# Recurrence of the RWKV-7 layer: running inverse in the other partition half, cut and left products alternating over four array quarters, initial matrix by VectorE

## The chip, the cores and the metric

The kernel runs on one core of one Trainium2 chip. The metric is the device time of one launch in microseconds (us), given as the median of several runs. TensorE (PE) multiplies matrices, VectorE (DVE), ScalarE (ACT) and GpSimd (POOL) work elementwise, and SyncE (SP) starts most transfers. A matmul appears in the trace as a weight load (PEld) and the matmul proper (PE).

## The reference, cut to what matters

Two transformer blocks run one after the other on 512 tokens of width 1024, in fp32. The first has attention and a mixture of 32 experts; the second contains an RWKV-7 recurrence with 12 heads of 64 channels, and that is where the change lies. Per head the reference steps through the tokens:

```python
def step(state, inp):
    r_t, w_t, k_t, v_t, kk_t, a_t = inp
    sa = -jnp.einsum('bhvk,bhk->bhv', state, kk_t)
    state = (state * w_t[:, :, None, :]
             + sa[..., None] * (kk_t * a_t)[:, :, None, :]
             + v_t[..., None] * k_t[:, :, None, :])
    y = jnp.einsum('bhvk,bhk->bhv', state, r_t)
    return state, y
```

Over a chunk of 64 tokens the answers `sa` depend on each other through a lower triangular 64x64 matrix. The kernel computes them for all tokens of a chunk at once with the inverse of one plus that matrix, one inverse per head and chunk.

## The kernel before, in words

`recurrence` (from L2228) handles four tiles `t` of 128 tokens. A tile has two chunks of 64 tokens, one in partitions 0 to 63 and one in 64 to 127, and 12 heads, so 24 inverses. Matrices of 64x64 use a quarter of the 128x128 array: the half of the rows is given by the partitions of the operands, the half of the columns by the partitions of the result.

Per tile, PE first makes products over tokens (`over_tokens`, L2380): `A`, its transpose `AT`, then eight transposes `tok` (L2507), then `BK`, `RB`, `RK`, and from them `BV` (L2520). ACT copies `A`, `tok` and `BV` out of PSUM (L2576), DVE masks the others (L2766, L2767, L2772). POOL makes the masked parts `Em` of `A` (`cut`, L2656) and the initial matrix `X` from `A` (L2668, L2670). `X` is the running inverse, `XT` its transpose, begun by DVE (L2766, L2767).

Then come five levels `l` (2x2 blocks of width 2, 4, 8, 16, 32) for four groups `g` of three heads each. A group's step has a *cut product* U = Em^T XT (`cut_product`, L2390; matmuls at L2400, six calls with 64 columns), copied by ACT to `U`, and, two groups later in PE's order, its *joined products* (L2411; matmuls at L2408): U^T X for the left half of each block, not at the last level, and X^T U for the right half, six calls of 32 columns each. DVE subtracts the first from `X` (L2790) and the second from `XT` (L2794). The cut product of the next level waits for that `XT`. All of these use the same partition half for operands and result, so two of the four quarters of the array. The order of the groups is written out by hand:

```python
for i in range(LV * G + 2):
    if i < LV * G:
        cut_product(t, i // G, i % G)
    if i >= 2:
        joined_products(t, (i - 2) // G, (i - 2) % G)
        if (i - 2) % G == G - 1:
            after_level(t, (i - 2) // G)
```

`after_level` does work of the tile before at the end of each level: `answers` (L2432, DVE L2699), `states` (L2443 and L2445, DVE L2704 and L2705) and `outputs` (L2455, L2457, L2464). For tiles 2 and 3 DVE also has the group norm of two tiles before (`variances` L2724, `scales` L2729 and L2730, `gates` L2738 and L2742, `low_parts` L2748). After the levels PE makes `H` (L2545) and `GT` (L2552).

Products whose result ACT takes go round banks 0 to 3 of PSUM, those that DVE takes round banks 4 to 7, in the order of the tables `a_no` and `d_no`; a product waits until the one four places ahead of it is taken.

Of the kernel before, what the change touches and what calls it, by code (L numbers as in the profile page):

```python
# [11 lines left out]

# [19 lines left out]
NT = S // P  # L32
# [2195 lines left out]
def recurrence(m, st, R, K, V, KA, B, wend, pg, bonus, y, room, split):  # L2228
# [30 lines left out]
    def placed(kbytes, *shape):  # L2259
# [21 lines left out]
    loaded, spilled, a_filled, a_freed, d_filled, d_freed, started, joined, step, centred, squared, varied, rooted, scaled, gated, rounded, \  # L2281
        parted = stage_signals(
            m, "tables_loaded", "bonus_loaded", "act_filled", "act_freed", "dve_filled", "dve_freed", "inverse_started", "level_cut", "rwkv_step",
# [19 lines left out]
    for t in range(NT + 1):  # L2303
        if t < NT:
            for par in range(2):
                number(a_no, "A", t, par)
                number(d_no, "AT", t, par)
            for i in range(4):
                for h in range(2):
                    number(a_no, "tok", t, i, h)  # L2310
            for kind in ("BK", "RB", "RK"):
                for par in range(2):
                    number(d_no, kind, t, par)
            for h in range(2):
                number(a_no, "BV", t, h)
# [34 lines left out]
    with nc.Block() as block:  # L2350
# [12 lines left out]
        def _(pe):  # L2363
# [16 lines left out]
            def over_tokens(banks, left, right, t, filled):  # L2380

                for j in range(RT):
                    for par, r in enumerate(side):
                        for c, rows in enumerate(side):
                            s = slice(t * P + c * HD, t * P + c * HD + HD)
                            last = T.matmul(banks[par][rows, j * HD:(j + 1) * HD], left[r, j, s], right[r, j, s], start=True, stop=True)
                        if j == RT - 1:
                            last.then_inc(filled.sem, 1)

            def cut_product(t, l, g):  # L2390

                pe.wait_ge(joined.sem, cuts(t, l, g // 2))
                if l == 0:
                    pe.wait_ge(d_freed.sem, d_done("AT", t, g // 2))
                else:
                    pe.wait_ge(d_freed.sem, d_done("XT", t, l - 1, g))
                bank = act_bank("U", t, l, g)
                for q in range(3):
                    for rows in side:
                        last = T.matmul(bank[rows, q * HD:(q + 1) * HD], Em[rows, l % 2, 3 * g + q, :], XT[rows, 3 * g + q, :],  # L2400
                                        start=True, stop=True)
                last.then_inc(a_filled.sem, 1)

            def half_columns(bank, left, right, g, l, s):
                for q in range(3):
                    for rows in side:
                        out = bank[rows, q * 32:(q + 1) * 32].rearrange("p (b w) -> p b w", w=2 << l)
                        last = T.matmul(out, left[rows, 3 * g + q, :], sided(right[rows, 3 * g + q, :], l, s), start=True, stop=True)  # L2408
                return last

            def joined_products(t, l, g):  # L2411

                pe.wait_ge(a_freed.sem, a_done("U", t, l, g))
                if l == 0:
                    pe.wait_ge(started.sem, started.at(2 * (2 * t + g // 2) + 2))
                if l < LV - 1:
                    half_columns(dve_bank("X", t, l, g), U, X, g, l, 0).then_inc(d_filled.sem, 1)
                half_columns(dve_bank("XT", t, l, g), X, U, g, l, 1).then_inc(d_filled.sem, 1)
# [81 lines left out]
            for t in range(NT):  # L2500
                over_tokens([act_bank("A", t, par) for par in range(2)], KA, B, t, a_filled)
                over_tokens([dve_bank("AT", t, par) for par in range(2)], B, KA, t, d_filled)
                for i, z in enumerate((KA, B, K, V)):
# [23 lines left out]
                for i in range(LV * G + 2):  # L2527
                    if i < LV * G:
                        cut_product(t, i // G, i % G)
                    if i >= 2:  # L2530
                        joined_products(t, (i - 2) // G, (i - 2) % G)
# [116 lines left out]
        def _(pool):  # L2648
# [10 lines left out]
            for t in range(NT):  # L2659
                for par in range(2):  # L2660
# [3 lines left out]
                    if t > 0:  # L2664

                        pool.wait_ge(d_filled.sem, d_filled.at(d_no["XT", t - 1, LV - 1, G - 1] + 1))
                    n = 2 * (2 * t + par)
                    Q.tensor_tensor(heads(X, par), heads(Am, par), six(levels[:, 0, :]), ALU.mult).then_inc(started.sem, 1)  # L2668
                    pool.wait_ge(started.sem, started.at(n + 1))
                    Q.tensor_tensor(heads(X, par), six(eye), heads(X, par), ALU.subtract).then_inc(started.sem, 1)  # L2670
# [5 lines left out]
        def _(dve):  # L2676
# [87 lines left out]
            for t in range(NT):  # L2764
                for par in range(2):
                    step_(Z.tensor_tensor(heads(XT, par), as6(bank("AT", t, par)), six(level1t), ALU.mult))  # L2766
                    Z.tensor_tensor(heads(XT, par), six(eye), heads(XT, par), ALU.subtract).then_inc(d_freed.sem, 1)  # L2767
                if t >= 2:
# [6 lines left out]
                for l in range(LV):  # L2775
# [4 lines left out]
                    for g in range(G):  # L2780
                        if l < LV - 1:
# [3 lines left out]
                            if l == 0:  # L2785
                                dve.wait_ge(started.sem, started.at(2 * (2 * t + g // 2) + 2))
                            else:
                                dve.wait_ge(d_freed.sem, d_done("X", t, l - 1, g))
# [22 lines left out]
    started.end(4 * NT), joined.end(2 * LV * NT), centred.end(NT), squared.end(NT), varied.end(NT), rooted.end(NT), scaled.end(NT)  # L2811
# [1049 lines left out]
```

## Time and profile before

| | us |
|---|---|
| time of the kernel, median of 3 runs (2830.67 to 2839.41) | 2833.32 |
| span of the profiled execution | 2832.6 |
| PE busy in that span | 2640.4 |
| DVE busy | 1879.9 |
| ACT busy | 1436.6 |
| POOL busy | 631.2 |

The page gives no time of the profiled execution other than its span, which is 0.7 us under the median of the runs. The recurrence's first product starts at 2046.1 us of the span, its levels begin at 2061.9, and the last right product of the fourth tile starts at 2211.7. PE is the busiest engine of the kernel as a whole, and in this stretch too. Busy time of PE is the union of pipelined matmuls: one of them takes about 0.22 us from start to end while the next may start 15 to 30 ns later, so a pause shorter than that leaves PE busy.

### The profile page before, as it was taken

The page shows a single profiled execution, that of the slowest core. Times are in us where ns is not written, and L with a number is a line of the kernel's source. Part 1 is how long each engine was busy: PE and PEld are TensorE (multiplying, and loading weights), DVE is VectorE, ACT ScalarE, POOL GpSimd, SP SyncE. Part 2 cuts the span into 40 slices and gives each one's busy share as a digit, 9 for nine tenths or more (in the row PEclk, how much of TensorE's full clock was granted, in tenths as well). Part 3 has the DMA queues.
Part 4 walks back from the last instruction along what each step waited for, and adds up shares of the span by engine and source line. Part 5 has one row for each costly group of instructions (what it writes and reads, how often), then busy time and mean ns, then how long its engine had stood idle before and what let it go on. Part 6 is the DMA issues. An engine that isn't in the chain of part 4 may idle for free. (4 is left out here: it accounts for less than half of the span.)

```text
span 2832.6 us, 44702 instructions
## 1 busy us (share of the span) xinstructions
PE 2640.4 (93%) x18058; PEld 2161.4 (76%) x18058; DVE 1879.9 (66%) x1858; ACT 1436.6 (51%) x1523; POOL 631.2 (22%) x247
## 2 busy tenths in 40 slices
PE   8989987999999999999999889888699799899998
PEld 6769775888888888888888658666498677888887
DVE  5575247899999999999999754448746433422234
ACT  4344334777777777777777542335334222522222
POOL 0002003244444444444444220000043000000000
PEclk9989997999999999999999989889899899999999
DMA  5344225899999999999999843421000223122221
GB/s 205 118 154 137 83 87 203 324 385 384 384 384 381 384 382 384 381 382 383 384 382 381 307 168 118 169 84 41 20 32 4 101 102 116 57 96 99 95 91 43
DMA packets 112279, 595.89 MB, mean 210 GB/s; under 512 B 12144, under 2 KB 13936, under 8 KB 65200
## 3 DMA queue, kind: packets, MB, share of 16 engines
q1 hardware_dynamic: 95200, 538.74, 48.6%
q0 software_dynamic: 7056, 25.69, 3.0%
q10 hardware_dynamic: 9888, 29.50, 2.7%
q8 instruction: 104, 1.70, 0.2%
q14 instruction: 31, 0.25, 0.0%
HBM read 568.72 MB, written 25.17 MB: 210 GB/s over the span
## 5 line engine op out<-in xcount | busy, mean ns | idle before, releaser
L1324 DVE TENSOR_TENSOR weights_low<-weight_ring,weights_high 128x2048 fp32r<-128x2048 f32 x384 | 865.3, 2285 | 56.8 <-ACT weights_high L1270 56.8
L1270 ACT CAST weights_high<-weight_ring 128x2048 fp32r<-128x2048 f32 x384 | 726.6, 1909 | 181.3 <-PE psum L1179 147.2
L1139 POOL TENSOR_SCALAR rank_onehot<-iota,members 128x128 bf16<-128x128 f32 x132 | 444.4, 3377 | 1.0 <-issue 0.2
L351 DVE TENSOR_TENSOR w_low<-weight_ring,w_high 128x2048 fp32r<-128x2048 f32 (+1 forms) x92 | 213.4, 2321 | 322.3 <-ACT w_high L346 322.0
L346 ACT CAST w_high<-weight_ring 128x2048 fp32r<-128x2048 f32 (+1 forms) x88 | 166.5, 1892 | 278.5 <-PE psum L379 143.8
L1179 PE MATMUL psum<-weights_high,expert_x_high 128*128 128x512 f32 x1024 | 278.7, 394 | 2.8 <-DVE expert_x_low L1328 2.8
L1179 PE MATMUL psum<-weights_low,expert_x_high 128*128 128x512 f32 x1024 | 275.4, 391 | 0.0
L1179 PE MATMUL psum<-weights_high,expert_x_low 128*128 128x512 f32 x1024 | 274.3, 390 | 0.0
L1133 POOL DMA_INDIRECT expert_x<-hidden,index x33 | 89.7, 2718 | 774.5 <-DVE index L1319 591.9
L1179 PEld LDWEIGHTS psum<-weights_low,expert_x_high 128*128 128x128 f32 x1024 | 193.3, 189 | 40.6
L1179 PEld LDWEIGHTS psum<-weights_high,expert_x_low 128*128 128x128 f32 x1024 | 193.0, 188 | 40.3
L1179 PEld LDWEIGHTS psum<-weights_high,expert_x_high 128*128 128x128 f32 x1024 | 190.8, 189 | 41.1 <-DVE expert_x_low L1328 3.2
L1202 PE MATMUL psum<-weights_high,expert_h_high 128*128 128x512 f32 x512 | 165.2, 404 | 4.1 <-DVE expert_h_low L1332 4.1
L379 PE MATMUL psum<-mix_hT_high,w_high 128*128 128x512 f32 x384 | 157.7, 411 | 6.5 <-PEq L1915 3.5
L1202 PE MATMUL psum<-weights_low,expert_h_high 128*128 128x512 f32 x512 | 159.6, 393 | 0.0
L1202 PE MATMUL psum<-weights_high,expert_h_low 128*128 128x512 f32 x512 | 158.6, 391 | 0.0
L382 PE MATMUL psum<-mix_hT_low,w_high 128*128 128x512 f32 x384 | 150.9, 393 | 0.0
L383 PE MATMUL psum<-mix_hT_high,w_low 128*128 128x512 f32 x384 | 150.8, 393 | 0.0
L2656 POOL TENSOR_TENSOR weight_ring<-weight_ring,X 128x384 f32<-128x384 f32 x40 | 40.6, 1021 | 493.5 <-DMA X<-in_consts 406.5
L379 PE MATMUL psum<-ffn_x_high,w_high 128*128 128x512 f32 x352 | 138.1, 392 | 3.8 <-PEq L3104 3.8
L382 PE MATMUL psum<-ffn_x_low,w_high 128*128 128x512 f32 x352 | 137.9, 392 | 0.0
L383 PE MATMUL psum<-ffn_x_high,w_low 128*128 128x512 f32 x352 | 137.9, 392 | 0.0
(548 smaller groups left out, 4958.0 us busy)
## 6 DMA issues: line engine op xcount, KB each, us to landing
weight_ring<-in_w_gu SPq DMA_DIRECT2D x256, 1024.0 KB, 8.9
weight_ring<-in_w_down SPq DMA_DIRECT2D x128, 1024.0 KB, 8.9
weight_ring<-in_w_in SPq DMA_DIRECT2D x35, 1024.0 KB, 5.3
weight_ring<-in_w_ada SPq DMA_DIRECT2D x24, 1024.0 KB, 4.8
weight_ring<-in_w_ffn_in SPq DMA_DIRECT2D x22, 1024.0 KB, 4.8
expert_table<-expert_y ACTq DMA_DIRECT2D x32, 512.0 KB, 9.3
weight_ring<-in_w_ffn_out SPq DMA_DIRECT2D x11, 1024.0 KB, 4.8
weight_ring<-in_w_out SPq DMA_DIRECT2D x8, 1024.0 KB, 4.8
```

Of the source, the lines that this page charges most:

```text
L346: self.m.nc.scalar.copy(high, w).then_inc(self.rounded.sem, 1)
L351: self.m.nc.vector.tensor_tensor(low, w, high.bitcast(F32), ALU.subtract).then_inc(self.ready.sem, 1)
L379: ins = m.nc.tensor.matmul(out, w[0][:, k, c], x[0][:, k, 0:n], start=(k == 0), stop=False)
L382: m.nc.tensor.matmul(out, w[0][:, k, c], x[1][:, k, 0:n], start=False, stop=False)
L383: ins = m.nc.tensor.matmul(out, w[1][:, k, c], x[0][:, k, 0:n], start=False, stop=(k == ktiles - 1))
L1133: nc.gpsimd.indirect_dma_start(x[:, :], None, hidden, bass.IndirectOffsetOnAxis(ap=ix[:, 0:1], axis=0)).then_inc(gathered.sem, 16)
L1139: last = nc.gpsimd.tensor_scalar(oc[:, t, :], iota[:, :], members[:, t, e], None, ALU.is_equal)
L1179: ins = T.matmul(ps[c][:, :], xs, w[:, c * 512:(c + 1) * 512], start=(k == 0 and i == 0), stop=False)
L1202: ins = T.matmul(ps[4 + c][:, :], xs, w[:, k * D + c * 512:k * D + (c + 1) * 512], start=(q == 0 and k == 0 and i == 0), stop=(q == DNN - ...
L1270: nc.scalar.copy(high[:, n % 4, :], slot(n)).then_inc(rounded.sem, 1)
L1324: V.tensor_tensor(low[:, n % 4, :], slot(n), high[:, n % 4, :].bitcast(F32), ALU.subtract).then_inc(ready.sem, 1)
L2656: Q.tensor_tensor(heads(Em[:, l % 2, :, :], par), heads(Am, par), six(levels[:, l + 1, :]), ALU.mult).then_inc(joined.sem, 1)
```

## The change

`X` and `U` now lie in the other partition half from their chunk: the cut product of the chunk in half c writes half 1-c, the left product reads `U` and `X` there and writes the same half, and the right product writes back to half c (`turned`). The cut product and the left product thus use different quarters, and the new `cuts_and_lefts` issues their calls in turn, one of the cut of group i and one of the left product of group i-2; the right product follows by itself.

Because `X` must begin in the other half, PE makes a third product over tokens, `A0`, with the halves of the result swapped, and DVE makes `X` from it with the two operations per half of the heads that POOL did before; they stand after those for `XT`. `A0` takes two more places in the round of DVE's banks, ahead of `BK`. POOL keeps `Em` alone, and the signal between it and PE and DVE (`inverse_started`) goes.

```diff
@@
             for par in range(2):
                 number(a_no, "A", t, par)
                 number(d_no, "AT", t, par)
+            for par in range(2):
+                number(d_no, "A0", t, par)
@@
-            def over_tokens(banks, left, right, t, filled):
+            def over_tokens(banks, left, right, t, filled, places=side):
...
-                        for c, rows in enumerate(side):
+                        for c, rows in enumerate(places):
@@
                 bank = act_bank("U", t, l, g)
                 for q in range(3):
-                    for rows in side:
-                        last = T.matmul(bank[rows, q * HD:(q + 1) * HD], Em[rows, l % 2, 3 * g + q, :], XT[rows, 3 * g + q, :],
-                                        start=True, stop=True)
-                last.then_inc(a_filled.sem, 1)
-
-            def half_columns(bank, left, right, g, l, s):
+                    for c in range(2):
+                        yield T.matmul(bank[side[1 - c], q * HD:(q + 1) * HD], Em[side[c], l % 2, 3 * g + q, :], XT[side[c], 3 * g + q, :],
+                                       start=True, stop=True)
+
+            def half_columns(bank, left, right, g, l, s, turned):
+
                 for q in range(3):
-                    for rows in side:
-                        out = bank[rows, q * 32:(q + 1) * 32].rearrange("p (b w) -> p b w", w=2 << l)
-                        last = T.matmul(out, left[rows, 3 * g + q, :], sided(right[rows, 3 * g + q, :], l, s), start=True, stop=True)
-                return last
-
-            def joined_products(t, l, g):
+                    for c in range(2):
+                        out = bank[side[1 - c if turned else c], q * 32:(q + 1) * 32].rearrange("p (b w) -> p b w", w=2 << l)
+                        yield T.matmul(out, left[side[c], 3 * g + q, :], sided(right[side[c], 3 * g + q, :], l, s), start=True, stop=True)
+
+            def left_products(t, l, g):
 
                 pe.wait_ge(a_freed.sem, a_done("U", t, l, g))
                 if l == 0:
-                    pe.wait_ge(started.sem, started.at(2 * (2 * t + g // 2) + 2))
+                    pe.wait_ge(d_freed.sem, d_done("A0", t, g // 2))
                 if l < LV - 1:
-                    half_columns(dve_bank("X", t, l, g), U, X, g, l, 0).then_inc(d_filled.sem, 1)
-                half_columns(dve_bank("XT", t, l, g), X, U, g, l, 1).then_inc(d_filled.sem, 1)
+                    yield from half_columns(dve_bank("X", t, l, g), U, X, g, l, 0, False)
+
+            def cuts_and_lefts(cut, left):
+
+                last = {}
+                for pair in itertools.zip_longest(cut_product(*cut) if cut else (), left_products(*left) if left else ()):
+                    for i, ins in enumerate(pair):
+                        last[i] = ins or last.get(i)
+                if last.get(0):
+                    last[0].then_inc(a_filled.sem, 1)
+                if last.get(1):
+                    last[1].then_inc(d_filled.sem, 1)
+
+            def right_products(t, l, g):
+
+                for last in half_columns(dve_bank("XT", t, l, g), X, U, g, l, 1, True):
+                    pass
+                last.then_inc(d_filled.sem, 1)
@@
                 over_tokens([dve_bank("AT", t, par) for par in range(2)], B, KA, t, d_filled)
+                over_tokens([dve_bank("A0", t, par) for par in range(2)], KA, B, t, d_filled, side[::-1])
@@
-                    if i < LV * G:
-                        cut_product(t, i // G, i % G)
+                    cuts_and_lefts((t, i // G, i % G) if i < LV * G else None, (t, (i - 2) // G, (i - 2) % G) if i >= 2 else None)
                     if i >= 2:
-                        joined_products(t, (i - 2) // G, (i - 2) % G)
+                        right_products(t, (i - 2) // G, (i - 2) % G)
@@
                     cut(t, 0, par)
-                    if t > 0:
-
-                        pool.wait_ge(d_filled.sem, d_filled.at(d_no["XT", t - 1, LV - 1, G - 1] + 1))
-                    n = 2 * (2 * t + par)
-                    Q.tensor_tensor(heads(X, par), heads(Am, par), six(levels[:, 0, :]), ALU.mult).then_inc(started.sem, 1)
-                    pool.wait_ge(started.sem, started.at(n + 1))
-                    Q.tensor_tensor(heads(X, par), six(eye), heads(X, par), ALU.subtract).then_inc(started.sem, 1)
@@
+                for par in range(2):
+                    step_(Z.tensor_tensor(heads(X, par), as6(bank("A0", t, par)), six(levels[:, 0, :]), ALU.mult))
+                    Z.tensor_tensor(heads(X, par), six(eye), heads(X, par), ALU.subtract).then_inc(d_freed.sem, 1)
```

PE inside the levels, one group's step. Before (L2400 are the cut product's calls, L2408 those of the left and then of the right product):

```order
L2400 MATMUL psum<-weight_ring 64x64 [waits act_freed,dve_freed,level_cut]
L2400 MATMUL psum<-weight_ring 64x64 x5
L2408 MATMUL psum<-weight_ring 64x32 [waits dve_freed,act_freed]
L2408 MATMUL psum<-weight_ring 64x32 x5
L2408 MATMUL psum<-weight_ring 64x32 [waits dve_freed]
L2408 MATMUL psum<-weight_ring 64x32 x5
```

In the changed kernel (L2403 the cut, L2411 left and right), where the second pair stands five times in a row:

```order
L2403 MATMUL psum<-weight_ring 64x64 [waits act_freed,dve_freed,level_cut]
L2411 MATMUL psum<-weight_ring 64x32 [waits dve_freed,act_freed]
L2403 MATMUL psum<-weight_ring 64x64
L2411 MATMUL psum<-weight_ring 64x32
...
L2411 MATMUL psum<-weight_ring 64x32 [waits dve_freed]
L2411 MATMUL psum<-weight_ring 64x32 x5
```

The same 18 calls stand in a step, with the same waits; the first twelve alternate between the two products.

DVE at the start of the third tile (t = 2). Before:

```order
L2766 TENSOR_TENSOR weight_ring<-psum,X 128x384 [waits dve_filled]
L2767 TENSOR_TENSOR weight_ring<-X,weight_ring 128x384 [waits rwkv_step]
L2724 TENSOR_REDUCE y_stats<-X 128x12 [waits y_squared]
L2725 TENSOR_SCALAR y_stats<-y_stats 128x12 [waits rwkv_step]
L2772 TENSOR_TENSOR weight_ring<-psum,X 128x384 [waits dve_filled] x2
```

In the changed kernel (L2777 and L2778 make `XT`, L2780 and L2781 make `X`, L2786 masks `BK`):

```order
L2777 TENSOR_TENSOR weight_ring<-psum,X 128x384 [waits dve_filled]
L2778 TENSOR_TENSOR weight_ring<-X,weight_ring 128x384 [waits rwkv_step]
L2780 TENSOR_TENSOR weight_ring<-psum,X 128x384 [waits dve_filled]
L2781 TENSOR_TENSOR weight_ring<-X,weight_ring 128x384 [waits rwkv_step]
L2735 TENSOR_REDUCE y_stats<-X 128x12 [waits y_squared]
L2736 TENSOR_SCALAR y_stats<-y_stats 128x12 [waits rwkv_step]
L2786 TENSOR_TENSOR weight_ring<-psum,X 128x384 [waits dve_filled] x2
```

Each pair of `XT` and of `X` stands twice, so four operations come between those for `XT` and the norm's and `BK`'s.

## Rows read from the trace of the kernel before

**Rows 1.** Head of the page.
```profile
span 2832.6 us, 44702 instructions
```

**Rows 2.** Windows: us; busy (count) PE, PEld, DVE, ACT, POOL; clock, DMA, GB/s.
```profile
2063.80:2083.80 20.00, 19.29 (x622) 18.76 (x622) 7.06 (x33) 6.05 (x19) 5.99 (x6) 1.00 0.02 5
2091.80:2129.45 37.65, 35.56 (x1254) 34.70 (x1253) 18.53 (x56) 10.88 (x31) 12.22 (x13) 1.00 0.02 5
2129.45:2174.00 44.55, 41.29 (x1379) 39.69 (x1380) 26.01 (x67) 17.49 (x48) 15.02 (x14) 1.00 0.02 4
```

**Rows 3.** Groups by line and form: count, busy us, mean ns, idle before.
```profile
L2408 PE MATMUL psum<-weight_ring 64*64 64x32 f32 x1728 | 65.2, 217 | 1.7 <-ACT weight_ring L2576 1.2 <-issue 0.2 <-DVE weight_ring L2794 0.2
```

**Rows 4.** Timeline of PE: start, duration, matmuls; four quarters (L2386), then two levels' steps.
```profile
2095.38 0.93 PE L2386 MATMUL psum<-rwkv_r,rwkv_k 64*64 64x64 f32 x48 [0.50 <-DVE weight_ring L2772]
...
2068.36 0.85 PE L2408 MATMUL psum<-weight_ring 64*64 64x32 f32 x24
...
2069.41 0.85 PE L2408 MATMUL psum<-weight_ring 64*64 64x32 f32 x24
```

**Rows 5.** Timeline of PE: two pauses that no semaphore explains.
```profile
2067.84 0.31 PE L2408 MATMUL psum<-weight_ring 64*64 64x32 f32 x5 [0.20 <-issue]
...
2129.54 0.33 PE L2552 MATMUL psum<-weight_ring,recurrence_room 64*64 64x64 f32 x5 [1.47 <-issue]
```

**Rows 6.** DMA queues in 2063.8 to 2083.8: packets, MB, share.
```profile
q8 instruction: 5, 0.08, 1.6%
```

**Rows 7.** Windows cut at the starts and ends of code packets (GB/s above 15).
```profile
2063.84:2065.46 1.62, 1.61 (x56) 1.62 (x56) 0.00 (x0) 0.96 (x3) 0.68 (x1) 1.00 0.00 0
2065.46:2066.45 0.99, 0.99 (x42) 0.99 (x38) 0.42 (x2) 0.32 (x1) 0.59 (x2) 1.00 0.06 17
2066.45:2067.84 1.39, 1.20 (x42) 1.14 (x39) 0.42 (x2) 0.32 (x2) 0.73 (x1) 1.00 0.00 0
...
2125.28:2127.20 1.92, 1.92 (x86) 1.92 (x88) 1.05 (x3) 0.78 (x2) 0.00 (x0) 1.00 0.00 0
2127.20:2128.18 0.98, 0.87 (x51) 0.73 (x47) 0.95 (x2) 0.63 (x2) 0.00 (x0) 1.00 0.06 17
2128.18:2129.53 1.35, 0.00 (x0) 0.00 (x0) 1.11 (x2) 0.00 (x0) 0.00 (x0) 1.00 0.00 0
...
2170.90:2174.08 3.18, 2.82 (x139) 2.68 (x133) 1.81 (x3) 1.44 (x3) 0.00 (x0) 1.00 0.03 8
```

**Rows 8.** Timeline: DVE after a right product, and PE's start after DVE's last subtraction.
```profile
2069.30 0.25 DVE L2790 TENSOR_TENSOR weight_ring<-weight_ring,psum 128x96 f32<-128x96 f32 x1 [0.63 <-PE psum L2408]
2069.48 0.25 DVE L2794 TENSOR_TENSOR weight_ring<-weight_ring,psum 128x96 f32<-128x96 f32 x1
...
2084.85 0.95 DVE L2794 TENSOR_TENSOR weight_ring<-weight_ring,psum 128x96 f32<-128x96 f32 x3 [1.08 <-PE psum L2408]
...
2085.86 0.56 PE L2545 MATMUL psum<-weight_ring 64*64 64x64 f32 x11 [0.35 <-DVE weight_ring L2794]
```

**Rows 9.** Timeline: DVE and POOL at the start of a tile; the last row has POOL idle.
```profile
2131.32 0.56 DVE L2766 TENSOR_TENSOR weight_ring<-psum,X 128x384 f32<-128x384 f32 x1 [1.99 <-PE psum L2386]
2131.91 1.40 DVE L2767 TENSOR_TENSOR weight_ring<-X,weight_ring 128x384 f32<-128x384 f32 x1
...
2132.85 1.32 POOL L2668 TENSOR_TENSOR weight_ring<-weight_ring,X 128x384 f32<-128x384 f32 x1
2133.81 0.78 DVE L2767 TENSOR_TENSOR weight_ring<-X,weight_ring 128x384 f32<-128x384 f32 x1
...
2137.52 1.73 DVE L2730 TENSOR_TENSOR X<-X,y_stats 128x768 f32<-128x768 f32 x1
...
2221.94 0.96 DVE L2730 TENSOR_TENSOR X<-X,y_stats 128x768 f32<-128x768 f32 x1
```

**Rows 10.** Timeline of DVE at the end of a level of the third tile.
```profile
2159.86 1.03 DVE L2699 SCALAR_TENSOR_TENSOR weight_ring<-psum,weight_ring 64x384 f32<-64x384 f32 x2 [0.24 <-PE psum L2432]
2160.93 1.03 DVE L2748 TENSOR_TENSOR y_low<-X,y_high 128x384 fp32r<-128x384 f32 x2
```

More of the change, by code:

```diff
@@ L13 @@
+import itertools
 import math
@@ L2280, in recurrence @@
     y_high, y_low = y
-    loaded, spilled, a_filled, a_freed, d_filled, d_freed, started, joined, step, centred, squared, varied, rooted, scaled, gated, rounded, \
+    loaded, spilled, a_filled, a_freed, d_filled, d_freed, joined, step, centred, squared, varied, rooted, scaled, gated, rounded, \
         parted = stage_signals(
-            m, "tables_loaded", "bonus_loaded", "act_filled", "act_freed", "dve_filled", "dve_freed", "inverse_started", "level_cut", "rwkv_step",
+            m, "tables_loaded", "bonus_loaded", "act_filled", "act_freed", "dve_filled", "dve_freed", "level_cut", "rwkv_step",
             "y_centred", "y_squared", "y_variance", "y_rooted", "y_scaled", "y_gated", "y_rounded", "y_parted")
@@ L2784, in _ @@
                             dve.wait_ge(d_filled.sem, d_filled.at(d_no["XT", t, l, g] + 1))
[L2785 to L2788, printed above, removed]
+                            dve.wait_ge(d_freed.sem, d_done("X", t, l - 1, g) if l else d_done("A0", t, g // 2))
                             xs = side_of(X, g, l, 0)
@@ L2810, in recurrence @@
     loaded.end(160), spilled.end(32), a_filled.end(NA), a_freed.end(NA), d_filled.end(ND), d_freed.end(ND)
-    started.end(4 * NT), joined.end(2 * LV * NT), centred.end(NT), squared.end(NT), varied.end(NT), rooted.end(NT), scaled.end(NT)
+    joined.end(2 * LV * NT), centred.end(NT), squared.end(NT), varied.end(NT), rooted.end(NT), scaled.end(NT)
     gated.end(2 * NT), rounded.end(2 * NT), parted.end(2 * NT)
```

## The prediction

> **What bounds the kernel now.** The page was read first: one execution spans 2832.6 us [rows 1], and the recurrence is a small part of it, so I looked at that part alone, with the windows, then PE's timeline, then the transfers that run there.
>
> PE is busy for 93 to 96% of three windows in it [rows 2], and one would take it for the bound. Its pace speaks against leaving it there. A step of a group (12 matmuls of a cut product, 24 of its joined products; each call is two matmuls in the trace, 144 half products of six calls make the 1728 of [rows 3]) repeats every 2069.41 - 2068.36 = 1.05 us, 29.2 ns a matmul, on two quarters of the array. The products over tokens alternate over four quarters: less the 0.22 us of the last one [rows 3], 48 take 0.93 - 0.22 = 0.71 us, 15.1 ns each [rows 4]. So four quarters do give PE twice the pace, and the change asks for that in the levels.
>
> But PE also pauses where no semaphore holds it: 0.20 us in the middle of a product, 1.47 us in another [rows 5]. What ends these pauses is code. Five code packets run in the first 20 us window, 0.08 MB, so 16 KB each [rows 6], and that window, cut from pause to pause, holds 622 + 622 weight loads and matmuls: 249 to a packet. The other windows, 10 and 11 packets long by the same count, give 251 and 251 [rows 2]. A block of code takes 20.00/5 = 4.00, 37.65/10 = 3.77 and 44.55/11 = 4.05 us.
>
> The cycle of one block shows in windows cut at a packet's edges (GB/s 17 while it runs): PE resumes at 2063.84, 1.62 us later the next packet begins, it takes 0.99 us, and PE resumes 1.39 us after its end: 4.00 us, with PE out of code before that [rows 7]. That this time doesn't depend on PE's pace is the point. In the stretch from 2125.28 PE runs partly on four quarters, has issued 86 + 51 matmuls by 2128.18, and then stands still until 2129.53: again 1.92 + 0.98 + 1.35 = 4.25 us for one block. The shortest I found is 3.18 us [rows 7]. With two quarters PE needs 125 matmuls x 29.2 ns = 3.65 us for a block. The code arrives at 3.8 to 4.0. In the levels **the loading of code sets the pace, and PE's own work is just under it**.
>
> **The change, part by part.** *Alternating products.* In 64 of the steps (16 a tile) 12 cut and 12 left matmuls go from 29.2 to 15.1 ns, 0.34 us a step; the block then holds some 2.5 us of PE work. The same 18 calls stay, so the number of blocks stays, and PE waits at each block's end instead. I take no gain. The ends for the range are nothing and the whole of what PE's and DVE's waits allow (first rival).
>
> Here a rule of the Trainium skill speaks against the row. Its page "Runtime: NRT & Kernel Launch", section "Instruction fetch mechanics", has code come in blocks of 16 KiB, 256 instructions, fetched while the one before runs, and calls the cost of a crossing "mostly hidden". The size agrees with [rows 6]; that it is hidden does not agree with the 1.47 us of [rows 5]. By the rule the sum would be the first rival's.
>
> *The product A0.* 24 calls a tile, 96 instructions, 96/251 = 0.38 of a block. At 3.77 us a block that is 1.45 us a tile, 5.8 us in all. Below, it costs nothing where PE stands waiting for ACT or DVE at a tile's start while code goes on loading. The second tile's window has hardly any such slack (3.77 us a block), the third's has some (4.05). I charge the second tile in full and the three others with about 0.55 each: 3.1 us.
>
> *X by DVE.* Two multiplications and two subtractions more a tile, ahead of BK and of the norm: 2 x (0.56 + 0.78) = 2.7 us. POOL loses four operations a tile. While POOL's ran, a DVE subtraction took 1.40 where the next took 0.78, and the norm's scaling 1.73 where it takes 0.96 with POOL idle [rows 9]: 0.62 + 0.77 = 1.4 us come back in the tiles with a norm. Net 1.3 us later on DVE's chain. This runs beside the loading of A0's code, so the larger of the two counts, not the sum, and 1.45 has been charged where it is larger. Bounds: nothing, or 2.7 us a tile if POOL's remaining cuts delay DVE as much as now.
>
> *POOL.* Its first masks come earlier; nothing waited for them in these rows. Where X is late, the left product of the first group waits; it has the whole chain BK, RB, RK, BV of PE as cover, and if that cover went, DVE's 2.7 us would be the price.
>
> *Banks.* A0 takes two places in DVE's round, so RB waits for A0's banks instead of AT's, at most the same 2.7 us, counted above.
>
> *Clock.* It is granted in full, 2.4 GHz, in all rows, also across the pause of 1.35 us [rows 7]; shorter, more frequent pauses are costed at nothing.
>
> Sum: +3.1 us on the profiled execution, 2832.6 to 2835.7 of span. The median of the runs stands 0.7 us above that span, so **2836 us**.
>
> **The rivals.** *Code is no bound, PE is.* Then a step falls from 1.05 us to what DVE's wait allows. The last right matmul of the step at 2068.36 starts at 2068.36 + 0.85 - 0.22 = 2068.99; DVE ends XT at 2069.73, 0.74 us later, and PE follows 0.06 us after DVE's end (2085.80 to 2085.86) [rows 8]. Two steps take 0.36 (cut and left) + 0.33 (right) + 0.80 = 1.49 us, so 0.75 a step, and 64 x 0.30 = 19.2 us are gained. Back go some 5 us at the ends of levels, where DVE's 1.03 us for the answers, in the later tiles 1.03 more for the low parts, stand ahead of the next level's first X [rows 10] and no longer fit beside PE (0.35 us for each of 12 ends, and 0.4 more at two), and 1.8 us of tile starts: -12.4, 2821 us. For it: PE's busy share and the near equality of 3.65 and 3.8. Against it: the pauses at every 250 instructions and the standstill at 2128.18. It decides if a block can load in under 3 us when PE asks sooner; no window shows that. The Trainium skill's rule above is this case.
>
> *DVE's chain becomes the bound at the tile starts (slower).* POOL's remaining masks still collide with DVE, X costs its full 2.7 us in three tiles, 8.1, and shares nothing with A0's code, 5.8: +13.9, 2847 us. For it: in the third tile DVE works without a pause from AT to RK. Against it: the two durations with POOL idle, and that the code loads while PE waits. It decides from the point where BK's masks start more than 1.5 us later, counted from the same tile's AT.
>
> *The quarters don't overlap in pairs of different products.* A step stays at 1.05 us, only A0 is paid: 2836 to 2839 us. Against it, the 15.1 ns of the products over tokens, which use the quarters in the same order.
>
> **How the numbers follow.** Code-bound as forecast 0.60, with 2828 to 2840 as its own range (A0 nearly hidden and waits of DVE absorbed, or A0 all exposed). First rival 0.18, second 0.14, third 0.08. A measurement of this kernel can tell about 0.3%, 8.5 us, from no change: 2824.8 and 2841.8. Faster is the first rival less its weaker forms, 0.16. Slower is the second and the upper tail of the first case, 0.17. The same, 0.67. The range 2820 to 2843 takes in the forecast case, the third and the greater part of the first rival, and leaves out the strong form of the second.
>
> **What would show it.** Right: in the levels 24 matmuls start within some 0.36 us, but blocks of 250 instructions still take 3.2 to 4.25 us, PE's idle time put down to "issue" grows from a few us to some 30, and PE is busy for much less of the levels; the stretch has one or two code packets more. DVE's scaling takes near 0.96 us in the third tile. Wrong: blocks of 3 us or less in a row, steps of 0.75 us without pauses (first rival), or BK's masks later by more than 1.5 us and PE waiting for them (second).

## The result: no change within 0.3%, and a little slower

The changed kernel takes 2837.77 us (median of 20 runs, 2831.77 to 2850.7), the kernel before in the same comparison 2830.75 us (20 runs, 2823.9 to 2839.41). The ratio is 1.0029, interval 1.0021 to 1.0037, so by the ratio 8.2 us more (5.9 to 10.5). The forecast was 2836 us and "the same"; both hold. The sum behind it said +3.1 us, and that did not hold. That 2836 came so near is in part luck: it stood on 2833.32 us for the kernel before, and with the 2830.75 us of this comparison the same sum gives some 2834.

The profile after, beside [rows 1]: the span is 2835.4 us.

Three windows over the levels of the first three tiles, cut from the first cut matmul to the first matmul of H, then three windows of 4 us in the second tile's levels. Columns as in [rows 2].

```profile
2060.07:2081.15 21.08, 17.12 (x685) 16.43 (x682) 7.81 (x36) 6.86 (x22) 5.99 (x6) 1.00 0.02 4
2094.20:2126.52 32.32, 28.68 (x975) 27.80 (x972) 11.87 (x44) 7.82 (x24) 5.99 (x6) 0.84 0.01 4
2141.85:2174.32 32.47, 27.70 (x974) 26.49 (x974) 14.71 (x50) 9.81 (x30) 5.98 (x6) 0.95 0.02 4
...
2112.00:2116.00 4.00, 3.64 (x115) 3.56 (x115) 1.22 (x6) 0.76 (x3) 0.00 (x0) 0.71 0.02 6
2116.00:2120.00 4.00, 4.00 (x82) 4.00 (x80) 1.29 (x4) 0.48 (x2) 0.00 (x0) 0.50 0.01 4
2120.00:2124.00 4.00, 4.00 (x85) 4.00 (x84) 1.25 (x5) 0.35 (x2) 0.00 (x0) 0.51 0.02 4
```

The same stretches of the kernel before:

```profile
2061.91:2085.86 23.95, 21.15 (x680) 20.37 (x676) 7.83 (x36) 6.87 (x22) 7.61 (x8) 1.00 0.02 4
2097.49:2125.81 28.32, 28.26 (x965) 27.82 (x964) 11.85 (x44) 7.73 (x24) 6.69 (x7) 1.00 0.02 4
2140.57:2171.57 31.00, 29.73 (x972) 29.19 (x973) 15.16 (x52) 9.66 (x30) 6.50 (x7) 1.00 0.01 4
```

In the first tile PE is busy for 4 us less, and the levels are 2.9 us shorter; in the second and third they are 4.0 and 1.5 us longer. So the work got shorter in PE, and time did not follow. In the second tile the granted clock falls to 0.50, that is 1.2 GHz, for some 10 us (the last two of these windows and a part of the 0.71 before them), and in the third it is 0.95 on average. No window of the levels before showed that.

The timeline of PE, two steps of the first tile, shows that the alternation itself works (start, duration; compare [rows 4]):

```profile
2066.34 0.21 PE L2411 MATMUL psum<-weight_ring 64*64 64x32 f32 x1
...
2066.68 0.22 PE L2403 MATMUL psum<-weight_ring 64*64 64x64 f32 x1
2066.73 0.47 PE L2411 MATMUL psum<-weight_ring 64*64 64x32 f32 x12
2066.96 0.25 PE L2403 MATMUL psum<-weight_ring 64*64 64x64 f32 x1
...
2068.88 0.28 PE L2403 MATMUL psum<-weight_ring 64*64 64x64 f32 x3
2069.91 0.27 PE L2403 MATMUL psum<-weight_ring 64*64 64x64 f32 x1 [0.76 <-issue]
```

Cut and left matmuls (L2403, L2411) interleave from 2066.34, the right product follows from 2066.73, and the next step begins at 2066.96. Three steps fit between 2066.21 and 2068.6. Then PE stands until 2069.91, in the middle of a cut product, with no semaphore to wait for. One code packet runs from 2067.63 to 2068.59, and PE resumes 1.32 us after its end: the cycle of [rows 7].

PE's waits from the first tile's first cut into the last H and GT (up to 2221 us; in the kernel before up to 2216), in us, times, longest:

```profile
PE psum L2411 <- issue: 7.2, 8, 1.3
PE psum L2403 <- issue: 3.9, 7, 1.0
PE psum L2389 <- issue: 2.5, 3, 1.5
PE psum L2411 <- ACT weight_ring L2594: 2.0, 4, 0.9
PE psum L2389 <- DVE weight_ring L2786: 1.6, 2, 1.1
PE psum L2463 <- issue: 1.5, 2, 1.1
PE psum L2389 <- DVE weight_ring L2781: 1.4, 2, 0.9
```

And the first rows of the same view of the kernel before, from its own first cut:

```profile
PE psum L2400 <- issue: 3.0, 4, 1.7
PE psum L2386 <- DVE weight_ring L2772: 2.6, 3, 1.6
PE psum L2552 <- issue: 1.8, 2, 1.5
```

With the smaller rows, "issue" grows from 5.6 to 16.7 us. Not all of it is code. In the trace of the changed kernel three of these pauses (0.23, 1.01 and 0.22 us) stand before an instruction that waits for a semaphore and end at other distances from a code packet (1.0 to 2.6 us); all the others end 1.2 to 1.5 us after a packet's end. In the kernel before, two (0.51 and 0.56) are of the first kind. The new row at the end of the list after, L2389 waiting for L2781, is the product RB that waits for A0's second bank.

DVE at the start of the third tile (answers to [rows 9]):

```profile
2130.83 0.56 DVE L2777 TENSOR_TENSOR weight_ring<-psum,X 128x384 f32<-128x384 f32 x1 [0.82 <-PE psum L2389]
2131.42 1.32 DVE L2778 TENSOR_TENSOR weight_ring<-X,weight_ring 128x384 f32<-128x384 f32 x1
...
2135.80 0.78 DVE L2781 TENSOR_TENSOR weight_ring<-X,weight_ring 128x384 f32<-128x384 f32 x1
...
2137.56 1.01 DVE L2786 TENSOR_TENSOR weight_ring<-psum,X 128x384 f32<-128x384 f32 x2
...
2138.74 0.96 DVE L2741 TENSOR_TENSOR X<-X,y_stats 128x768 f32<-128x768 f32 x1
```

BK's masks (L2786) now start 2137.56 - 2130.83 = 6.73 us after AT's first operation. In the kernel before they start at 2136.34, 5.02 us after the first of [rows 9]. PE waited for them there too; the masks before, PE's wait before and PE's wait after:

```profile
2136.34 1.01 DVE L2772 TENSOR_TENSOR weight_ring<-psum,X 128x384 f32<-128x384 f32 x2
...
2137.50 0.93 PE L2386 MATMUL psum<-rwkv_r,rwkv_k 64*64 64x64 f32 x48 [1.62 <-DVE weight_ring L2772]
```

```profile
2138.72 0.94 PE L2389 MATMUL psum<-rwkv_r,rwkv_k 64*64 64x64 f32 x45 [1.06 <-DVE weight_ring L2786]
```

### The profile page after: what moved, and what is told of

It reads as the page before. It is cut to its first block and busy times, and to the rows that moved or that the text cites. A ratio compares the mean times of both kernels' runs of the same rounds, so it can differ in the third digit from the quotient of the medians.

```text
span 2835.4 us, 45082 instructions
## 1 busy us (share of the span) xinstructions
PE 2631.5 (93%) x18250; PEld 2151.9 (76%) x18250; DVE 1886.7 (67%) x1874; ACT 1436.8 (51%) x1523; POOL 616.4 (22%) x231
## 5 line engine op out<-in xcount | busy, mean ns | idle before, releaser
L347 ACT CAST w_high<-weight_ring 128x2048 fp32r<-128x2048 f32 (+1 forms) x88 | 166.5, 1892 | 279.3 <-PE psum L380 144.0
```

Source lines behind the costliest of these rows:

```text
L347: self.m.nc.scalar.copy(high, w).then_inc(self.rounded.sem, 1)
```

## The experiments

Theory 1 is the forecast's: the length of PE's code sets the time. Rival 1 is PE's own matmul time (with the waits between PE and DVE), rival 2 DVE's chain at the tile starts. The first four kernels were run together, then three, then one.

**e1: the written alternation taken out** (of the changed kernel, as in e2, e4, e5 and e7).

```diff
-  for pair in itertools.zip_longest(cut_product(...), left_products(...)):
+  for pair in itertools.chain(((z, None) for z in cut_product(...)), ((None, z) for z in left_products(...))):
```

> The changed kernel with its alternation taken out: each step issues its six cut products, then its six left products, then its six right products. The turned halves, the A0 product and X by VectorE stay; no call is added or removed, so TensorE's code is as long as in the changed kernel. Theory 1 (the levels last as long as their code takes to load): no loss; with fewer pauses at the ends of the code blocks, the dips of the granted clock that the changed kernel shows in its second tile (0.50 over 8 us) go away, worth 0 to 4 us: 2833 to 2839 us. Rival 1 (a chain of TensorE and VectorE bounds the levels, the alternation did gain there and something else ate it): the 64 alternated steps lose 0.34 us each, 2855 to 2859 us. Rival 2 (VectorE's chain at the tile starts bounds): 2835 to 2840 us, with the tile starts as long as in the changed kernel.

Measured: 2835.6 us, ratio 1.0033 (1.0019 to 1.0046). No loss, as theory 1 had it; but the run tells less than I meant it to. The timeline of PE, one step of the third tile:

```profile
2145.46 0.39 PE L2403 MATMUL psum<-weight_ring 64*64 64x64 f32 x6
2145.64 0.25 PE L2411 MATMUL psum<-weight_ring 64*64 64x32 f32 x2
2145.66 0.28 PE L2403 MATMUL psum<-weight_ring 64*64 64x64 f32 x3
...
2145.83 0.52 PE L2411 MATMUL psum<-weight_ring 64*64 64x32 f32 x18
2146.16 0.27 PE L2403 MATMUL psum<-weight_ring 64*64 64x64 f32 x2
```

The left matmuls stand behind all twelve cut matmuls in the program, and still the first of them start before the cut's last six: their quarters are idle. The step lasts 2146.16 - 2145.46 = 0.70 us, no longer than with the written alternation. What makes the products run beside each other is that they lie in different quarters, and e1 keeps that. e5 takes it away. The expectation that the dips of the clock go away failed: the granted clock is 0.91 in the first tile's levels, and 0.80 and 0.90 at the starts of the second and fourth tile.

**e2: code added that costs PE no time.**

```diff
-  for last in half_columns(dve_bank("XT", ...), X, U, g, l, 1, True):
+  again = half_columns(<bank of X>, U, X, g, l, 0, False) if l < LV - 1 else ()
+  for last, same in itertools.zip_longest(half_columns(dve_bank("XT", ...), X, U, g, l, 1, True), again):
```

> The changed kernel with each left product made a second time, into the same bank and with the same values, alternating with the right product over the two quarters that the right product leaves idle. TensorE gets 64 x 6 = 384 calls or 1,536 instructions more (6 code blocks of 256), that run beside others; no other engine gets an instruction or a later release. Theory 1: 6 blocks x 3.85 us = 23 us more, 2855 to 2864 us. Rival 1: six matmuls more lie in the shade of the six right ones, 0 to 4 us more: 2838 to 2842 us. Rival 2: the same as rival 1.

Measured: 2861.06 us (median of 5 runs), ratio 1.0099 (1.0082 to 1.0117). Against the changed kernel's 1.0029 that is 0.0070, 19.8 us more (14 to 25 with both intervals), 3.3 us for each of the six blocks. Rival 1's 0 to 4 us are some 10 us or more away. PE's waits in it, the first rows:

```profile
PE psum L2411 <- issue: 14.3, 15, 1.4
PE psum L2403 <- issue: 4.1, 5, 1.8
```

The added matmuls did find their place beside the right ones; what grew is PE's standing still without a wait, in the products that got more code. Each of these pauses ends 1.2 to 1.6 us after the end of a code packet.

Two things in e2 differ from what was expected. The signal that a left product is done now stands behind the added one, so DVE gets X later; but no cut product waits for DVE in this trace. And the granted clock falls further, to 0.70 on average in the first tile's levels and 0.82, 0.91 and 0.86 in the others, which could be the price in place of the code. From packet to packet, a block in these levels takes 3.82 us on average where the clock is 1.00 (17 blocks, PE busy for 2.90 us of each) and 3.99 us where it is lower (14 blocks). So the price of a block is there at the full clock.

**e3: the A0 product alone, in the kernel before.**

```diff
+  banks = [dve_bank("AT", t, par) for par in range(2)]
+  over_tokens(banks, KA, B, t, None, side[::-1])
-  over_tokens([dve_bank("AT", t, par) for par in range(2)], B, KA, t, d_filled)
+  over_tokens(banks, B, KA, t, d_filled)
```

> The kernel before with the A0 product alone: at each tile start the 24 calls of the product in opposite halves are issued ahead of the AT product and into AT's banks, which AT then writes over. 96 instructions more a tile (0.38 code block), no bank, no VectorE work and no wait more; X is made by GpSimd as before. Theory 1: 0.55 to 1.45 us a tile, 2 to 6 us in all: 2833 to 2837 us. Rival 2 (VectorE's chain bounds the tile starts): about 0 to 2 us, 2831 to 2833 us.

Measured: 2832.88 us beside 2829.01, ratio 1.0017 (1.0007 to 1.0026): 4.8 us (2.0 to 7.4). This is A0's code with no operation of DVE and no bank behind it. It is also A0's matmuls, 0.7 us a tile at the 15.1 ns of [rows 4] (2.9 us in all), and they stand ahead of AT here. The run doesn't separate the two.

**e4: code taken away that cost PE no time.**

```diff
-  yield from half_columns(dve_bank("X", t, l, g), U, X, g, l, 0, False)
+  yield from itertools.islice(half_columns(dve_bank("X", t, l, g), U, X, g, l, 0, False), 1)
...
-  Z.tensor_tensor(xs, xs, made(z, l), ALU.subtract).then_inc(d_freed.sem, 1)
+  Z.tensor_tensor(xs, xs, made(<bank of the right product>, l), ALU.subtract).then_inc(d_freed.sem, 1)
```

> The changed kernel with one call in six of each left product (the other five are left out, and VectorE's update of X reads the bank of the right product in place of them, so the values of X are not the inverse). 320 calls or 1,280 instructions less, 5 code blocks; VectorE's and ScalarE's instructions stay. Theory 1: 5 blocks x 3.85 us = 19 us less, less what other bounds come next: 2817 to 2826 us. Rival 1: these calls ran beside the cut products, 0 to 3 us less: 2834 to 2838 us.

Measured: 2824.61 us, ratio 0.9985 (0.9975 to 0.9996), 12.5 us less than the changed kernel (9 to 16). That is 2.5 us for each of the five blocks: theory 1's direction, two thirds of its full price, and well outside rival 1. In the profiled executions the levels of the four tiles are 16.8 us shorter in sum, and the three stretches from H to the next tile's first cut 3.3 us longer. That part of the gain is given back at the tile starts is not shown by this: the execution took 2817.02 us, 7.6 us under e4's median, and kernels with the same code at the tile starts differ there by as much (see A0 below).

**e5: X by VectorE, without the quarters.**

```diff
-  over_tokens([dve_bank("A0", t, par) for par in range(2)], KA, B, t, d_filled, side[::-1])
+  over_tokens([dve_bank("A0", t, par) for par in range(2)], KA, B, t, d_filled)
-  yield T.matmul(bank[side[1 - c], ...], Em[side[c], ...], XT[side[c], ...], ...)
+  yield T.matmul(bank[side[c], ...], Em[side[c], ...], XT[side[c], ...], ...)
-  for last in half_columns(dve_bank("XT", t, l, g), X, U, g, l, 1, True):
+  for last in half_columns(dve_bank("XT", t, l, g), X, U, g, l, 1, False):
```

(and the loop of e1.)

> The A0 product and X by VectorE alone: the changed kernel with X in the same partition half as before (the A0 product and the cut and right products into the same halves as in the kernel before), and with cut, left and right products one after the other. No product then finds idle quarters beside it (with the turned halves the first left matmuls of a step ran beside the cut's own even where they were issued after them, at 2145.46 to 2145.83 us of that run's trace). Theory 1 (the code's length decides): the changed kernel's code, TensorE's own work again just under it, so few pauses and no dip of the clock in the levels: 2832 to 2839 us. Rival 1 (TensorE's chain bounds the levels): 2855 to 2859 us.

Measured: 2835.66 us beside 2828.64, ratio 1.0018 (1.0004 to 1.0032), 5.1 us. With no product beside another the kernel is no slower than with four quarters in use (3.1 us less than the changed kernel, -8 to +1). Rival 1's 20 us are excluded. Its levels, cut as above:

```profile
2060.42:2081.95 21.53, 20.67 (x679) 20.29 (x676) 7.80 (x36) 6.79 (x22) 6.00 (x6) 1.00 0.02 4
2095.91:2125.16 29.25, 28.40 (x967) 27.93 (x964) 11.83 (x44) 7.75 (x24) 5.99 (x6) 1.00 0.02 4
2140.84:2172.50 31.66, 29.87 (x972) 29.21 (x973) 14.63 (x50) 9.71 (x30) 6.00 (x6) 1.00 0.02 4
```

PE is busy for 20.67 us where the changed kernel needs 17.12, in stretches of 21.53 and 21.08 us. That is the change's gain and its disappearance in two rows.

**e7: PE's work lengthened without code.**

```diff
-  yield T.matmul(out, left[side[c], 3 * g + q, :], sided(right[side[c], 3 * g + q, :], l, s), ...)
+  z = sided(right[side[c], 3 * g + q, :], l, s).unsqueeze(1).to_broadcast([HD, copies, 32 // (2 << l), 2 << l])
+  yield T.matmul(out, left[side[c], 3 * g + q, :], z, ...)        # copies = 3 for the right products
```

> The changed kernel with TensorE's work lengthened without any code: each right product's moving operand is read three times over (96 columns in place of 32; the two copies go to columns of the bank that nobody reads). At 0.85 ns a column a pass, as the 128-column transposes run, a matmul of a quarter takes about 82 ns in place of 58, 0.28 us more a step, 80 steps. Theory 1: TensorE has about 0.35 us a step to spare in the changed kernel, so no loss; with the pauses filled the granted clock stays at 1.00 in the levels, 0 to 4 us less: 2832 to 2839 us. Rival 1 (TensorE's work bounds the levels of the changed kernel too): 22 us more, 2857 to 2862 us.

Measured: 2837.84 us, ratio 1.0032 (1.0015 to 1.0048): 0.8 us from the changed kernel (-4 to +6). The expectation's price for rival 1 was twice too high: of a right product's twelve matmuls six run in each quarter, so 24 ns more each make 0.14 us a step and 11 us in all. 11 is excluded too. Its groups by form, from the first cut on, and one wide product of its timeline:

```profile
L2412 PE MATMUL psum<-weight_ring 64*64 64x96 f32 x960 | 59.4, 244 | 3.4 <-issue 3.4
```

```profile
2152.01 0.67 PE L2412 MATMUL psum<-weight_ring 64*64 64x96 f32 x12
```

0.67 us for twelve, 0.47 in the changed kernel; by these rows it is 0.20 us a step and 16 us in all, excluded as well. The levels of this execution had the granted clock at 1.00 throughout, and they were not shorter for it: 118.6 us in the four tiles, 116.8 in the changed kernel, 113.3 in e5. So a few us of PE's added work may have cost time; that none did is not shown.

**Code packets and time.** From the first cut of the first tile to the last matmul of the recurrence, the profiled executions have (DMA queue of instructions, windows; the last two columns go only to the last matmul of the fourth GT, because behind it PE waits 4.3 to 4.9 us for DVE in each of these kernels and has the clock at 0.50 for a while):

| kernel | code packets | us | us to GT | granted clock to GT |
|---|---|---|---|---|
| before | 41 | 176.5 | 156.7 | 1.00 |
| after | 42 | 183.4 | 163.3 | 0.96 |
| e1 | 42 | 183.4 | 163.4 | 0.96 |
| e7 | 42 | 183.3 | 164.6 | 1.00 |
| e3 | 42 | 178.4 | 159.9 | 1.00 |
| e5 | 42 | 178.5 | 161.1 | 1.00 |
| e2 | 49 | 207.9 | 187.7 | 0.86 |
| e4 | 38 | 166.5 | 149.1 | 1.00 |

Each row is one execution. Seven packets more than after take 24.5 us more (3.5 each; 19.8 in all by the timed runs), four fewer 16.9 less (12.5 by the timed runs). The five kernels with 42 packets have the same calls in the levels, with PE's work there shorter (after, e1), as before (e3, e5) or in between (e7), and lie within 5 us. From packet to packet, at a clock of 1.00 in the levels, a block takes 3.94 us on average before, 4.03 after, 3.97 in e1, 4.00 in e5 and 4.16 in e7, while PE is busy for 3.85, 3.38, 3.29, 3.86 and 3.64 us of it. PE's work per block changes and the block's time hardly does. In the kernel before and in e5 PE's own work fills the block almost whole, so these two alone could not tell the two bounds apart. In e4 it does so too (3.92 of 4.16 us), which may be why a block taken away there returned less. The exact packet rows of two of them, after and e2:

```profile
q8 instruction: 42, 0.69, 1.6%
```

```profile
q8 instruction: 49, 0.80, 1.6%
```

**e6 and e8: less code at the tile starts, a try at a faster kernel.** If code is the price, calls should be saved. In the kernel before, AT and RB have the same stationary operand B, BK and RK have K; each pair becomes one call with 128 moving columns.

```diff
+  T.matmul(banks[par][rows, j % 3 * P:(j % 3 + 1) * P], left[r, j, s], both[r, 0:5:4, j, s], ...)   # both: R and KA
...
-  step_(Z.tensor_tensor(heads(XT, par), as6(bank("AT", t, par)), six(level1t), ALU.mult))
+  step_(Z.tensor_tensor(group(XT, g), part(z, 1), three(level1t), ALU.mult))
+  Z.tensor_tensor(group(RB[:, t % 2, :, :], g), part(z, 0), three(upeq), ALU.mult).then_inc(d_freed.sem, 1)
...
```

> The kernel before with less code at the tile starts: the products over tokens that have the same stationary operand are made by one call with 128 moving columns (AT and RB from B, BK and RK from K). 48 calls or 192 instructions a tile less, 0.75 code block; TensorE's columns stay as many. VectorE masks half a bank at a time: 16 masks and scalings a tile in place of 10. Theory 1: 3 blocks in all x 3.85 = 11.6 us less at the full price, less what VectorE's six more instructions a tile take: 2818 to 2826 us. Rival 1 (TensorE's matmul time): as many columns, no gain, 2828 to 2832 us. Rival 2 (VectorE's chain at the tile starts bounds): 2831 to 2838 us.

Measured: 2832.98 us, ratio 1.0008 (0.9993 to 1.0023). Three packets fewer (38), and no gain. By the ratio it is 2.3 us more (-2 to +7), so the time alone doesn't decide between rival 1 and rival 2; the trace does. DVE at the start of the third tile, then PE's product BV there:

```profile
2132.45 0.36 DVE L2782 TENSOR_TENSOR weight_ring<-psum,X 128x192 f32<-128x192 f32 x1 [2.53 <-PE psum L2399]
...
2136.99 0.34 DVE L2784 TENSOR_TENSOR weight_ring<-psum,X 128x192 f32<-128x192 f32 x1
2137.26 0.94 DVE L2736 TENSOR_REDUCE y_stats<-X 128x12 f32<-128x768 f32 x1
2138.23 0.68 DVE L2737 TENSOR_SCALAR y_stats<-y_stats 128x12 f32<-128x12 f32 x1
2138.82 0.34 DVE L2790 TENSOR_TENSOR weight_ring<-psum,X 128x192 f32<-128x192 f32 x1
...
2139.61 0.34 DVE L2791 TENSOR_TENSOR weight_ring<-psum,X 128x192 f32<-128x192 f32 x1
...
2141.18 0.96 DVE L2742 TENSOR_TENSOR X<-X,y_stats 128x768 f32<-128x768 f32 x1
```

```profile
2140.06 2.56 PE L2532 MATMUL psum<-recurrence_room,weight_ring 64*64 64x64 f32 x48 [1.79 <-issue]
```

From 2132.45 DVE works without a pause to 2142.14. PE stands for 1.79 us before BV and starts it at 2140.06, 0.11 us after DVE's mask at 2139.61 ends, which BV waits for (the view puts the pause down to "issue", but no code packet ran in the 5.9 us before). So DVE's chain has become the bound, and the norm's variance (L2736, L2737) stands in the middle of it. The turn of the scaled y follows BV at 2142.55, the tile's first cut behind it; DVE had ended the scaling before. In this execution (2840.09 us, the longest of e6's) the granted clock was 0.56 from BV's start to that cut, which makes BV longer. The levels of the four tiles are 2.9 us shorter than in the kernel before and the three tile starts 7.9 us longer.

> The kernel with the shared weights (e6), and VectorE's two variance operations of the norm (0.9 and 0.7 us in tiles 2 and 3) moved ahead of its work on XT, where it stood idle for 2.5 us in e6's third tile. Nothing else is changed. Theory 1 with VectorE's chain as the next bound at the tile starts (in e6 the masks of BK came 1.6 us later for the variance, and the first cut of the tile waited for the scaled y behind them): 1 to 2 us less in each of tiles 2 and 3, 2827 to 2831 us. Rival (the shared calls cost TensorE as much time as they save in code, VectorE has nothing to do with it): as e6, 2831 to 2835 us.

The edit, against e6:

```diff
+  if t >= 2:
+      variances(t - 2)
   <XT and RB masks>
-  if t >= 2:
-      variances(t - 2)
   <BK and RK masks>
```

Measured: 2829.14 us beside 2827.23, ratio 0.9998 (0.9987 to 1.0008). 2.8 us below e6 by the ratios, what the expectation had, though the two intervals overlap. It is no faster than the kernel before: in the third tile DVE again works through from AT to the scaling (2128.23 to 2136.29), and PE waits for it:

```profile
2136.35 0.87 PE L2498 MATMUL psum<-ident,X 128*128 128x128 f32 x6 [0.29 <-DVE X L2742]
2137.15 0.92 PE L2413 MATMUL psum<-weight_ring 64*64 64x64 f32 x24
```

No version that beats both kernels came out of this.

## Why the prediction was right, and where its sum was not

*The levels are bound by code.* Right, and shown from both sides: code without PE time costs 19.8 us (e2), PE time without code costs 0.8 us (-4 to +6) where PE as the bound would cost 11 to 16 (e7), code taken away without PE time brings 12.5 us (e4), and giving up the quarters altogether loses nothing (e5). The Trainium skill's page "Runtime: NRT & Kernel Launch", section "Instruction fetch mechanics", calls the crossing of a block mostly hidden. In this stretch the runs decide otherwise: 3.3 us for a block added, 2.5 for one removed.

*The alternation gains nothing, PE waits at the ends of blocks.* Right. In the step shown 22 of the 24 cut and left matmuls start within 0.34 us (2066.34 to 2066.68; two cuts came at 2066.21), near the forecast's 0.36 for all; packets in the first tile's levels start 3.57 to 4.39 us apart; the stretch has one packet more. "Issue" grew to 16.7 us and not to some 30. Two things took its place: at a granted clock of 0.50 PE's work fills the block (the windows at 2116 and 2120 have no pause at all), and PE waits 2.0 us for ACT's copies of U (1.2 before).

*A0: "I charge the second tile in full and the three others with about 0.55 each: 3.1 us".* This is a term that was mis-sized, as far as the runs can tell: e3 measures 4.8 us for the A0 product alone (2.0 to 7.4, so 3.1 is not excluded); the full price in every tile was 5.8. It makes up 1.7 of the 5.1 us that the sum fell short; the rest is under "What is left". I had taken the slack of the third tile's window as that of the other tiles too. From the first matmul of H to the next tile's first cut, by the timelines of PE:

| tile start | before | after | e3 |
|---|---|---|---|
| second tile | 11.6 | 13.1 | 14.2 |
| third | 14.8 | 15.3 | 14.7 |
| fourth | 12.8 | 15.1 | 15.3 |

The third behaves as charged (+0.6, -0.1). The fourth pays 2.4 to 2.6 us, not 0.55. These are single executions, though. The changed kernel, e1, e5 and e7 have the same calls at their tile starts, and these sum to 43.5, 47.1, 45.5 and 43.7 us; the fourth alone takes 15.1 to 17.3. So the split by tile is not safe, while all of them stand above the 39.2 of the kernel before.

*X by DVE runs beside A0's code.* Borne out. The sign that I gave for the second rival did appear: BK's masks come 1.71 us later, more than the 1.5 of its threshold, and PE waits 1.06 us for them in the third tile. In the kernel before it had waited 1.62 us there, so the wait is not new. And e3, which has the A0 product and none of DVE's new work, has tile starts as long as the changed kernel's (44.2 and 43.5 us in all, 39.2 before), and e5, which has DVE's work as well, is 0.3 us from e3 (-5 to +5), so the rival's 8.1 us on top of A0 are excluded. In the term itself, the scaling fell to 0.96 us as forecast, but L2778 in the third tile still took 1.32 us, so 0.62 of the 1.4 us did not come back there (in the fourth tile it took 0.56). That POOL made it long, as the term assumed, is not shown: POOL's cuts run from 2131.33 to 2136.16, beside this operation and beside three like it of 0.77 and 0.78 us, and in the kernel before POOL ran beside the 0.78 of [rows 9] too. The variance's second operation, 0.95 us before, took 0.17.

*The clock "costed at nothing".* The granted clock fell to 0.50 in the second tile after pauses of 1.01 and 1.34 us, which I had not allowed for. In that execution the three blocks of the dip took 3.33, 5.72 and 4.44 us by their packets' starts, some 1.5 us over three ordinary ones of 4.0. Whether it counts in the median is open: e7 had no dip in its levels and the same time.

*What is left.* 8.2 us were measured; e3's 4.8 stands for A0, and e5's 5.1 for A0 and X together. The three kernels with the turned halves (after, e1, e7: 1.0029, 1.0033, 1.0032) all lie above the two without (1.0017, 1.0018), by some 4 us. In the profiled executions it is 2 to 5 us (us to GT in the table). The intervals overlap, and no run isolates it; the dips of the clock were one candidate, e7 speaks against it. The forecast put the step that bears on it, the levels with the turned halves, at nothing; whether that is wrong remains open.

*The rivals.* The first falls by e2, e5 and e7. The second did not act in this change at its price, but it is right behind: e6 and e8 took code away at the tile starts and met DVE's chain there in their traces. The third falls by the timeline.

## What to carry to other kernels

Before products are spread over the quarters of the array, count instructions: where many small matmuls follow each other and PE pauses with "issue" as the only reason, divide the window by the number of code packets in it, and compare with PE's own time for as many instructions. Here 3.8 to 4.0 us of code stood over 3.65 us of work, so taking a third off the work gained nothing, and 24 more calls a tile cost 4.8 us of the 5.8 that their code would (2.0 to 7.4). A change there must save calls, and the chain of the next engine must be looked at first: at these tile starts DVE had little slack to give (e6, e8).

## What the runs showed of the hardware

- Matmuls need not be written alternately to run in different quarters at once: in e1 left matmuls started while six matmuls ahead of them in the program had not (2145.64 and 2145.66).
- After PE had worked in four quarters with pauses of about 1 us in every 4, the granted clock fell from 1.00 to 0.50 for some 10 us in the second tile, and in e2, with more pauses, for longer (a mean of 0.86 from the first cut to the last GT, 0.96 in the changed kernel, 1.00 in e5). It doesn't always: in the levels of e4 and e7, which have pauses too, it stayed at 1.00, as in e3 and e5, where PE hardly pauses. It is not bound to levels on four quarters: in e6, whose levels use two, it fell to 0.50 at the starts of the third and fourth tile, right after PE had stood for 1.79 and 1.92 us (a mean of 0.90 in both stretches from H to the first cut).
- A block of code cost 3.3 us when added (2.4 to 4.2 by the interval) and returned 2.5 when removed (1.7 to 3.2); whether the two differ is not shown.
- PE's pauses for code end at a steady distance from a packet: 1.2 to 1.6 us after its end in e2, with 26 pauses of 0.23 to 1.85 us.
